# Two mixture-of-experts layers in a twelve-stage block: expert weights issued earlier, from two queues, and the layers' last steps rewritten

## The chip, the cores and the metric

The kernel runs on one core of a Trainium2 chip. TensorE (PE) multiplies matrices, VectorE (DVE), ScalarE (ACT) and GpSimd (POOL) do the rest, and SyncE (SP) issues DMAs; ACT can issue DMAs too, on a queue of its own. The metric is the device time of one launch in microseconds, as the median of several runs.

## The reference, cut to what matters

One sequence of 256 tokens with 1024 channels goes through an attention-and-convolution mixer, a feed-forward layer, a retention mixer, a second feed-forward layer, and then through this block (two layers: pooling and a mixture, latent attention and a mixture):

```python
def second_block(x, ...):
    x = x + pool_mixer(rms_norm_2(x, pool_norm[0]), ...)
    x = x + hier_moe(rms_norm_2(x, ffn_norm[0]), ...)
    x = x + mla_attention(rms_norm_2(x, attn_norm[0]), ...)
    x = x + hier_moe(rms_norm_2(x, ffn_norm[1]), ...)
    return rms_norm_2(x, final_norm)

def hier_moe(h, ...):          # top-1 of 4 groups, then top-2 of the 8 experts in it
    ...
    return (jax.nn.silu(xr @ w_gate[e]) * (xr @ w_up[e])) @ w_down[e]   # for each of 32 experts
```

Everything is float32. An expert has three matrices of 2 MB (gate, up, down), so that a mixture layer reads 96 x 2 MB = 201 MB, and every expert's matrices are read, whatever the routing.

## The kernel before, in words

The program is written by hand, engine by engine, with semaphores; nothing reorders it. All of an engine's instructions run in the order in which its block function (at the end) calls them.

**Weights.** A *unit* is 2 MB, 16 KB on each of 128 partitions. `ring` holds six units (`SLOTS`), and all weights of all layers go through it in turn: `units.load` waits until the semaphore `used` tells that the slot's last unit was consumed, then issues. A mixture layer has four more places (`extra`, `EX`), so that ten units (`WHEEL`) can be there at a time. Place k of `extra` may be in several pieces: `extra[0]` and `extra[1]` are one piece in `work`; `extra[2]` is `late` (12 KB a partition) and 4 KB of `work`; `extra[3]` is `xnT` (8 KB) and pieces of 6 KB and 2 KB of `work`. In a layer unit i goes to place i % 10: ring slots for 0 to 5, `extra` for 6 to 9.

**A mixture layer.** First the routing (`route_pe`, `route_dve`), then 16 pairs of experts (`pair_pe`, `pair_act`, `pair_dve`), 64 token places each. A pair takes six units: gate of the even and the odd expert (units 6s and 6s+1), up (6s+2, 6s+3), down (6s+4, 6s+5). PE works on both experts at once, half of its columns each, so that each of its three steps starts when *both* units are there. A step of gate, up or down is 32 or 64 matmul instructions at line 1832 or 1856. Between them: ACT's Silu (`sg`, line 1869), DVE's product `e_h` (line 1908), PE's transposes (line 1845), ACT's copy `e_hT` (line 1873), and, once in two pairs (`j == 1`), the gather of the next two pairs' tokens on PE (`fill_pe`, lines 1789 and 1790). The combination of the pair before (`combine_pe`) stands ahead of the down step. `give` adds 2 to `used` after each step.

**Loads of a layer.** `moe_load` runs on SP: six ring slots, then seven pieces of `extra`, in one order, some behind waits for other stages to leave the memory; then unit i from 10 on as soon as `used` tells that unit i - 10 was consumed. In SP's block function it stands behind the DMAs of two tables: `band` (waits for the last slab but one of the second feed-forward layer) and `rows` (waits for that layer's end).

**Ends.** The last pair of a layer gathers too, though no pair follows. The final norm's weights come as a 0.5 MB DMA (`final_in`), and the final scaling starts when both tiles' norms are there.

Of the kernel before, what the change touches and what calls it, by code (L numbers as in the profile page):

```python
# [14 lines left out]
P = 128  # L15
# [127 lines left out]
def build(nc, const, decay_in, band_in, params, rows, x_in, w_in, w_out, wq, wk, wv, wg, wo_r, w_up, w_down, pool_w, w_dkv, w_uk, w_uv,  # L143
# [6 lines left out]
    with ctx:  # L150
# [163 lines left out]
        slot_id, slot_gate = scratch(292, 1), scratch(293, 1)  # L314
        route_at = 5632
# [909 lines left out]
        def ret_dve(dve, units, link):  # L1225
# [32 lines left out]
            dve.wait_ge(E("decay_in"), 16)  # L1258
# [61 lines left out]
        def mla_load(units):  # L1320
# [411 lines left out]
        TOTAL = {"xg": 2 * N_PAIRS, "sel": N_PAIRS // 2, "xg_ps": 2 * N_PAIRS, "gu_ps": 2 * N_PAIRS, "sg": N_PAIRS, "h": N_PAIRS,  # L1732
# [24 lines left out]
        def more_steps(l):  # L1757
            return Steps(f"more{l}", 0, {"y_ps": 1})
# [62 lines left out]
        def pair_pe(pe, q, g, j, six, meanwhile=None, gathered=None):  # L1821
# [15 lines left out]
            if j == 1:  # L1837
                q.wait(pe, "sel", g + 1)
                for f, b in enumerate(FILLS):
                    if f >= 2:  # L1840
                        q.wait(pe, "xg", 4 * g + f - 1)
                    fill_pe(q, b, f)
# [8 lines left out]
            for n in range(2):  # L1851
                if n == 1:
                    q.wait(pe, "add", 4 * s)
                for c in range(4):
                    for e in range(2):
                        last = nc.tensor.matmul(PS[CAP * e:CAP * (e + 1), 2 + n, :], e_hT[:, c, CAP * e:CAP * (e + 1)],  # L1856
                                                part_of(w[e], c)[n], start=(c == 0), stop=(c == 3))
                last.then_inc(q["y_ps"], 1)
# [5 lines left out]
        def pair_act(act, q, g, j, meanwhile=None):  # L1864
# [397 lines left out]
```

## Time and profile before

| | us |
|---|---|
| median of 3 runs | 1860.55 (1856.47 to 1864.1) |
| the profiled execution, its own time | 1859.58 |
| its span in the trace | 1857.7 |
| first mixture layer, first gate step to last down step | 794.61 to 1245.50 |
| second mixture layer, the same | 1397.95 to 1845.14 |
| PE busy in the span | 91% |

Times below are microseconds from the start of the span. The two mixture layers take 898 of the 1857.7 us, and the rest is the four stages of the first block (to about 750), pooling, and latent attention (1248 to 1371). In the views an engine's name with a small q (SPq, ACTq) is its sequencer, which waits and issues DMAs.

### The profile page before, as it was taken

The page shows a single profiled execution, that of the slowest core. Times are in us where ns is not written, and L with a number is a line of the kernel's source. Part 1 is how long each engine was busy: PE and PEld are TensorE (multiplying, and loading weights), DVE is VectorE, ACT ScalarE, POOL GpSimd, SP SyncE. Part 2 cuts the span into 40 slices and gives each one's busy share as a digit, 9 for nine tenths or more (in the row PEclk, how much of TensorE's full clock was granted, in tenths as well). Part 3 has the DMA queues.
Part 4 walks back from the last instruction along what each step waited for, and adds up shares of the span by engine and source line. Part 5 has one row for each costly group of instructions (what it writes and reads, how often), then busy time and mean ns, then how long its engine had stood idle before and what let it go on. Part 6 is the DMA issues. An engine that isn't in the chain of part 4 may idle for free.

```text
span 1857.7 us, 22354 instructions
## 1 busy us (share of the span) xinstructions
PE 1694.0 (91%) x9108; PEld 1107.4 (60%) x9108; DVE 863.3 (46%) x1440; ACT 492.7 (27%) x758; POOL 46.4 (3%) x39
## 2 busy tenths in 40 slices
PE   6988999899998999799998888979889999898896
PEld 5867999897778999644443333436674344333343
DVE  3567777674657776623332223332462333231333
ACT  4445444443445444311000000012331101000101
POOL 0100000000000000300000000000020000000000
PEclk9999999999999999899999999999889999999999
DMA  9424656564434550899999999984367999999995
GB/s 372 161 68 137 204 196 190 173 196 167 136 128 166 184 178 23 365 407 426 425 425 425 425 425 425 426 365 181 115 249 304 424 425 426 424 427 424 426 425 221
DMA packets 114102, 542.86 MB, mean 292 GB/s; under 512 B 5344, under 2 KB 51552, under 8 KB 89056
## 3 DMA queue, kind: packets, MB, share of 16 engines
q1 hardware_dynamic: 113440, 539.25, 73.4%
q10 hardware_dynamic: 576, 2.41, 0.3%
q8 instruction: 61, 1.00, 0.2%
q14 instruction: 25, 0.20, 0.0%
HBM read 540.59 MB, written 1.05 MB: 292 GB/s over the span
## 4 chain that ended last, share of the span: by engine, by line
PE 70%; DMA 20%; DVE 5%; ACT 2%; issue 1%; POOL 0%; SPq 0%; DVEq 0%; POOLq 0%; ACTq 0%
PE PS L1832 13%; PE PS L629 12%; DMA ring<-w_up 11%; PE PS L630 11%; PE PS L631 11%; PE PS L1856 8%; DMA work<-w_up 8%; PE PS L1789 2%; PE PS L497 2%; PE PS L1790 2%; PE PS L1818 1%; PE PS L1817 1%; DMA ring<-even_w_in 1%; PE PS L1845 1%; DVE e_w_lo L662 1%
## 5 line engine op out<-in xcount | busy, mean ns | idle before, releaser
L1832 PE MATMUL PS<-ring,work 128*64 128x512 f32 x1280 | 286.7, 602 | 31.8 <-DMA ring<-w_up 23.6
L1832 PEld LDWEIGHTS PS<-ring,work 128*64 128x64 f32 x1280 | 98.4, 139 | 215.6 <-issue 215.3
L1908 DVE SCALAR_TENSOR_TENSOR work<-PS,small,work 128x512 f32<-128x512 f32 x32 | 24.0, 751 | 408.4 <-PE PS L1832 408.4
L1856 PE MATMUL PS<-ring,work 128*64 128x512 f32 x640 | 143.4, 601 | 1.6 <-ACT work L1873 1.6
L1832 PE MATMUL PS<-work 128*64 128x512 f32 x528 | 131.0, 606 | 11.5 <-DMA work<-w_up 9.3
L1886 DVE TENSOR_TENSOR y_lo<-PS,y_hi 128x512 fp32r<-128x512 f32 x64 | 44.3, 692 | 167.5 <-ACT y_hi L1879 167.5
L1873 ACT ACTIVATE work<-PS 128x512 f32<-128x512 f32 x32 | 19.1, 598 | 349.5 <-PE PS L1845 349.5
L1095 DVE TENSOR_TENSOR r_w_lo<-ring,r_w_hi 128x1024 fp32r<-128x1024 f32 x64 | 78.2, 1224 | 65.9 <-ACT r_w_hi L1088 64.7
L629 PE MATMUL PS<-f_x_hi,f_w_gate_hi 128*128 128x256 f32 x352 | 100.0, 284 | 5.4 <-DVE work L1030 3.5
L1879 ACT ACTIVATE y_hi<-PS 128x512 fp32r<-128x512 f32 x64 | 38.2, 597 | 249.1 <-PE PS L1856 249.1
L1088 ACT ACTIVATE r_w_hi<-ring 128x1024 fp32r<-128x1024 f32 x64 | 68.0, 1064 | 120.7 <-PE PS L631 120.7
L630 PE MATMUL PS<-f_x_lo,f_w_gate_hi 128*128 128x256 f32 x352 | 99.5, 283 | 0.0
L631 PE MATMUL PS<-f_x_hi,f_w_gate_lo 128*128 128x256 f32 x352 | 99.4, 282 | 0.0
L630 PE MATMUL PS<-f_x_lo,f_w_value_hi 128*128 128x256 f32 x352 | 98.8, 281 | 0.0
L629 PE MATMUL PS<-f_x_hi,f_w_value_hi 128*128 128x256 f32 x352 | 98.7, 281 | 0.0
L631 PE MATMUL PS<-f_x_hi,f_w_value_lo 128*128 128x256 f32 x352 | 98.7, 281 | 0.0
L1856 PEld LDWEIGHTS PS<-ring,work 128*64 128x64 f32 x640 | 45.6, 138 | 88.6 <-issue 88.6
L1832 PEld LDWEIGHTS PS<-work 128*64 128x64 f32 x528 | 45.5, 140 | 80.0 <-issue 80.0
L1893 DVE TENSOR_TENSOR x_res<-x_res,PS 128x512 f32<-128x512 f32 x128 | 79.4, 682 | 22.4 <-PE PS L1818 22.4
L1789 PE MATMUL PS<-sel,hs_hi 128*128 128x256 f32 x288 | 76.5, 305 | 1.5 <-DVE sel L1771 1.5
L1832 PE MATMUL PS<-late,work 128*64 128x512 f32 x144 | 67.2, 619 | 10.3 <-DMA work<-w_up 5.9
L976 ACT ACTIVATE work<-PS,work 128x256 f32<-128x256 f32 x88 | 40.7, 473 | 131.6 <-DVEq L1036 71.5
(323 smaller groups left out, 3591.7 us busy)
## 6 DMA issues: line engine op xcount, KB each, us to landing
ring<-w_gate SPq DMA_DIRECT2D x40, 2048.0 KB, 34.2
ring<-w_up SPq DMA_DIRECT2D x40, 2048.0 KB, 32.2
ring<-w_down SPq DMA_DIRECT2D x40, 2048.0 KB, 34.2
ring<-ffn_w_up SPq DMA_DIRECT2D x22, 2048.0 KB, 8.8
work<-w_gate SPq DMA_DIRECT2D x12, 2048.0 KB, 29.5
work<-w_down SPq DMA_DIRECT2D x12, 2048.0 KB, 33.7
work<-w_up SPq DMA_DIRECT2D x12, 2048.0 KB, 35.6
ring<-ffn_w_down SPq DMA_DIRECT2D x22, 1024.0 KB, 6.1
```

What stands on the lines that cost most here:

```text
L629: nc.tensor.matmul(dst, lhs[0], rhs[0], start=start, stop=False, skip_group_check=True)
L630: nc.tensor.matmul(dst, lhs[0], rhs[1], start=False, stop=False, skip_group_check=True)
L631: return nc.tensor.matmul(dst, lhs[1], rhs[0], start=False, stop=stop, skip_group_check=True)
L976: nc.scalar.activation(f_u[:, m, :], bank(4 + m)[:, 0:S], ACT.Copy, scale=f_cw[:, 3 * m + 2:3 * m + 3]).then_inc(E("ffn_t"), 1)
L1088: nc.scalar.activation(r_w[q % 3][0][:, :], raw_quarter(units, q), ACT.Copy).then_inc(E("q_round"), 1)
L1095: nc.vector.tensor_tensor(r_w[q % 3][1][:, :], raw_quarter(units, q), r_w[q % 3][0][:, :].bitcast(F32), ALU.subtract).then_inc(E("q_split" ...
L1789: nc.tensor.matmul(dst, hs_hi[:, t, c, :], sel[:, t, :], start=(t == 0), stop=False)
L1832: last = nc.tensor.matmul(PS[CAP * e:CAP * (e + 1), what, :], xg[:, c, at:at + CAP], chunk_of(w[e], c), start=(c == 0), stop=(c == DC - 1))
L1856: last = nc.tensor.matmul(PS[CAP * e:CAP * (e + 1), 2 + n, :], e_hT[:, c, CAP * e:CAP * (e + 1)], part_of(w[e], c)[n], start=(c == 0), sto ...
L1879: nc.scalar.activation(y_hi[:, n * BANK:(n + 1) * BANK], bank(2 + n), ACT.Copy).then_inc(q["y_hi"], 1)
L1886: nc.vector.tensor_tensor(y_lo[:, half], bank(2 + n), y_hi[:, half].bitcast(F32), ALU.subtract).then_inc(q["y_lo"], 1)
L1893: nc.vector.tensor_tensor(v, v, bank(COMBINE[n][t]), ALU.add).then_inc(q["add"], 1)
```

## The change

1. `band` and `rows` are issued by ACT, in its own order: ahead of norm 4 (the one before pooling). SP goes straight from the pooling weights to `moe_load`.
2. `moe_early`: the first unit of `extra[0]` and the smallest piece of `extra[3]` are issued ahead of the second feed-forward layer's weights, and for the second mixture between the fourth and the fifth of the attention's eight loads. In `moe_load` the places that come free earlier go first.
3. From unit 10 on SP issues only the even units (even experts). The odd ones are issued by ACT, inside `pair_act`, after it has itself seen a step end (`refill`).
4. The last pair doesn't gather (`gather_pe` is skipped; the rounds for overflowing experts, which don't run here, get their own). The layer's last two units come in two halves, and the last down step takes its channels in two halves.
5. The final norm's weights come as 4 KB, are spread over the partitions by eight matmuls into PSUM, and the final scaling of a tile waits for that tile's norm alone.

```diff
@@ norm_pe
-                pe.wait_ge(E("band_in"), 16)
+                pe.wait_ge(E("table_in"), 32)
@@ mla_load
             units.load(view(units.slot()[:, 0:2 * D], 2, D), w_uv.rearrange("(c p) n -> p c n", p=P))
+            meanwhile()
@@ pair_pe
-            if j == 1:
-                q.wait(pe, "sel", g + 1)
...
+            if j == 1 and not final:
+                gather_pe(pe, q, g)
...
+            for halves in ((0, 1), (2, 3)) if final else ((0, 1, 2, 3),):
+                if halves[0]:
+                    pe.wait_ge(E("last_half"), 32 * final)
+                for n in range(2):
+                    if n == 1:
+                        q.wait(pe, "add", 4 * s)
+                    for c in halves:
...
@@ pair_act
             q.wait(act, "gu_ps", 2 * s + 1)
             give(act, q)
+            if refill:
+                refill(1)
...
             nc.scalar.activation(e_hT, bank(6, 4, P), ACT.Copy).then_inc(q["hT"], 1)
+            if refill:
+                refill(3)
             for n in range(2):
                 q.wait(act, "y_ps", 2 * s + n + 1)
                 if n == 1:
                     give(act, q)
+                    if refill:
+                        refill(5)
@@ new
+        def moe_early(sp, l):
+            for k, i in ((0, 0), (3, 2)):
+                unit = SLOTS + k
+                extra_fill(sp, k, i, expert_source(l, 2 * (unit // 6), unit % 6))
...
+        def put_unit(eng, l, i):
+            src, r = expert_source(l, 2 * (i // 6), i % 6), i % WHEEL
+            if r < SLOTS:
+                n = moe_first(l) + i // WHEEL * SLOTS + r
+                dst, cut = ring[:, n % SLOTS, :], UNIT // 2 if i >= MOE_UNITS - 2 else UNIT
+                eng.dma_start(dst[:, 0:cut], src[:, 0:cut]).then_inc(loaded[n % SLOTS], 16)
+                if cut < UNIT:
+                    eng.dma_start(dst[:, cut:], src[:, cut:]).then_inc(E("last_half"), 16)
+            else:
+                for piece in range(len(extra[r - SLOTS])):
+                    extra_fill(eng, r - SLOTS, piece, src)
@@ moe_load
             for i in range(WHEEL, MOE_UNITS):
-                sp.wait_ge(used, first + i - WHEEL + 1)
...
+                if i % 2 == 0:
+                    sp.wait_ge(used, first + i - WHEEL + 1)
+                    put_unit(sp, l, i)
+                units.n += i % WHEEL < SLOTS
@@ moe_act
+                def refill(k):
+                    if 6 * s + k + WHEEL < MOE_UNITS:
+                        put_unit(act, l, 6 * s + k + WHEEL)
@@ SyncE's block
             ret_load(units)
+            moe_early(sp, 0)
             ffn_load(sp, units, 1)
             pool_load(units)
-            sp.wait_ge(E("ffn_d"), 1 + 2 * (N_SLABS - 1))
-            sp.dma_start(pl_band.rearrange("p a b -> p (a b)"), band_in).then_inc(E("band_in"), 16)
-            sp.wait_ge(E("ffn_ps"), 4 * NT)
-            sp.dma_start(late[:, 0:2 * D], rows[:, 0:2 * D]).then_inc(E("rows_in"), 16)
             moe_load(sp, units, 0)
...
-            mla_load(units)
+            mla_load(units, lambda: moe_early(sp, 1))
@@ ScalarE's block
             ffn_act(act, units, 1)
+            act.wait_ge(E("ffn_d"), 1 + 2 * (N_SLABS - 1))
+            act.dma_start(pl_band.rearrange("p a b -> p (a b)"), band_in).then_inc(E("table_in"), 16)
+            act.wait_ge(E("ffn_ps"), 4 * NT)
+            act.dma_start(late[:, 0:2 * D], rows[:, 0:2 * D]).then_inc(E("rows_in"), 16)
             norm_act(act, link, 4)
@@ VectorE's block
-            dve.wait_ge(E("n_rstd"), 9 * NT)
-            dve.wait_ge(E("final_in"), 16)
+            dve.wait_ge(E("fin_ps"), 1)
             for t in range(NT):
...
+                dve.wait_ge(E("n_rstd"), 8 * NT + t + 1)
```

The first place is ACT at the end of the second feed-forward layer. Before, the layer's last instruction (L993) is followed by norm 4's sums of squares over the four halves of x (L412), each of which waits for that half's addition alone (`ffn_add`):

```order
L993 ACTIVATE work<-work 128x512 [waits ffn_u]
L412 ACTIVATE hs,small<-x_res 128x512 [waits ffn_add]
L414 ACTIVATE small<-small 128x1 [waits act_link]
L412 ACTIVATE hs,small<-x_res 128x512 [waits ffn_add,act_link]
L416 ACTIVATE small<-small 128x1 [waits act_link]
```

The same place in the changed kernel:

```order
L2218 DMA work<-band 128x1536 [waits ffn_d]
L2220 DMA late<-rows 128x2048 [waits ffn_ps]
L413 ACTIVATE hs,small<-x_res 128x512 [waits ffn_add]
L415 ACTIVATE small<-small 128x1 [waits act_link]
L413 ACTIVATE hs,small<-x_res 128x512 [waits ffn_add,act_link]
L417 ACTIVATE small<-small 128x1 [waits act_link]
```

Two DMAs have come between, and the second waits for all of the layer's products (`ffn_ps`) before any square can start.

The second place is ACT in the pairs of the first mixture layer, here the second and the third pair (Silu, `e_hT`, and the two halves of `y_hi`). Before:

```order
L1869 ACTIVATE work<-PS 128x512 [waits moe_gu_ps,moe_h]
L1873 ACTIVATE work<-PS 128x512 [waits moe_hT_ps]
L1879 ACTIVATE y_hi<-PS 128x512 [waits moe_c_ps,moe_y_ps]
L1879 ACTIVATE y_hi<-PS 128x512 [waits moe_y_ps,moe_c_ps]
L1869 ACTIVATE work<-PS 128x512 [waits moe_gu_ps,moe_h]
```

The same stretch in the changed kernel:

```order
L1946 DMA work<-w_down 128x4096 [waits moe_gu_ps]
L1880 ACTIVATE work<-PS 128x512 [waits moe_h]
L1884 ACTIVATE work<-PS 128x512 [waits moe_hT_ps]
L1946 DMA xnT<-w_gate 128x2048
L1946 DMA work<-w_gate 128x1536
L1946 DMA work<-w_gate 128x512
L1894 ACTIVATE y_hi<-PS 128x512 [waits moe_c_ps,moe_y_ps]
L1963 DMA ring<-w_up 128x4096 [waits moe_y_ps]
L1894 ACTIVATE y_hi<-PS 128x512 [waits moe_c_ps]
```

One odd unit is issued ahead of the Silu, one behind `e_hT` (here the unit in three pieces), and one between the halves of `y_hi`.

The third place is SP's queue in the same layer, its refills from unit 10 on. Before:

```order
L1952 DMA ring<-w_down 128x4096 [waits used] x2
L1952 DMA ring<-w_gate 128x4096 [waits used] x2
L1952 DMA ring<-w_up 128x4096 [waits used] x2
L1937 DMA work<-w_down 128x4096 [waits used] x2
L1937 DMA late<-w_gate 128x3072 [waits used]
L1937 DMA work<-w_gate 128x1024
L1937 DMA xnT<-w_gate 128x2048 [waits used]
L1937 DMA work<-w_gate 128x1536
L1937 DMA work<-w_gate 128x512
```

And in the changed kernel:

```order
L1963 DMA ring<-w_down 128x4096 [waits used]
L1963 DMA ring<-w_gate 128x4096 [waits used]
L1963 DMA ring<-w_up 128x4096 [waits used]
L1946 DMA work<-w_down 128x4096 [waits used]
L1946 DMA late<-w_gate 128x3072 [waits used]
L1946 DMA work<-w_gate 128x1024
```

SP's ten units in 13 DMAs have become five units in 6 DMAs; the other five, in 7 DMAs, stand on ACT.

## Rows read from the trace of the kernel before

**Rows 1.** The page's DMA traffic in 40 equal slices, and its packets by size.

```profile
GB/s 372 161 68 137 204 196 190 173 196 167 136 128 166 184 178 23 365 407 426 425 425 425 425 425 425 426 365 181 115 249 304 424 425 426 424 427 424 426 425 221
DMA packets 114102, 542.86 MB, mean 292 GB/s; under 512 B 5344, under 2 KB 51552, under 8 KB 89056
```

**Rows 2.** Chain that ended last, in order of time (start us, us, what).

```profile
794.61 7.02 PE PS L1832 x32
...
821.82 13.73 PE PS L1832 x64
...
873.28 13.73 PE PS L1832 x64
...
1185.43 37.90 DMA ring<-w_up
1223.46 8.59 PE PS L1832 x32
1238.46 7.04 PE PS L1856 x32
...
1397.95 7.02 PE PS L1832 x32
...
1838.10 7.04 PE PS L1856 x32
```

**Rows 3.** SP's timeline around the end of the second feed-forward layer.

```profile
697.20 0.38 SPq L371 DMA_DIRECT2D ring<-pool_w  x1
...
750.17 0.34 SPq L2105 DMA_DIRECT2D late<-rows  x1
```

**Rows 4.** Busy time by stretch (engines, then PEclk, DMA share, GB/s).

```profile
754.00:756.00 2.00, 2.00 (x14) 1.83 (x13) 0.69 (x1) 0.00 (x0) 0.00 (x0) 1.00 1.00 422
...
1254.00:1256.00 2.00, 1.84 (x9) 1.84 (x10) 0.00 (x0) 0.00 (x0) 0.00 (x0) 0.50 0.06 19
...
1395.00:1400.00 5.00, 5.00 (x27) 3.52 (x27) 4.08 (x15) 1.68 (x4) 0.00 (x0) 0.78 0.00 0
```

**Rows 5.** ACT's timeline: a DMA issue, and norms 4 and 8.

```profile
348.30 0.34 ACTq L2153 DMA_DIRECT2D late<-decay  x1
...
751.72 0.29 ACT L416 ACTIVATE small<-small 128x1 f32<-128x1 f32 x1
...
1847.48 0.63 ACT L412 ACTIVATE hs<-x_res 128x512 f32<-128x512 f32 x1 [1.35 <-DVE x_res L1893]
...
1851.15 0.29 ACT L416 ACTIVATE small<-small 128x1 f32<-128x1 f32 x1
```

**Rows 6.** PE's timeline at the start of norms 4 and 6.

```profile
753.48 0.70 PE L470 MATMUL PS<-work,hs 128*128 128x256 f32 x2 [3.34 <-DVE hs L442]
...
1254.16 3.46 PE L479 MATMUL PS<-tables,hs 128*128 128x128 f32 x16 [5.91 <-DVE hs L442]
```

**Rows 7.** DMA queues from 6 to 9 us (q10 ACT's, q1 SP's): packets, MB.

```profile
q10 hardware_dynamic: 156, 0.94, 76.8%
q1 hardware_dynamic: 145, 0.29, 25.9%
```

**Rows 8.** Timeline of the second mixture's last pair, PE and DVE.

```profile
1831.61 0.39 PE L1789 MATMUL PS<-sel,hs_hi 128*128 128x256 f32 x1
1831.81 0.75 DVE L1908 SCALAR_TENSOR_TENSOR work<-PS,small,work 128x512 f32<-128x512 f32 x1 [17.04 <-PE PS L1832]
...
1835.59 0.65 PE L1845 MATMUL PS<-tables,work 128*128 128x128 f32 x4
```

**Rows 9.** Timeline of the final norm, POOL and DVE.

```profile
1850.58 0.57 POOL L436 TENSOR_TENSOR small<-small,tables 128x1 f32<-128x1 f32 x1 [464.98 <-ACT small L416]
...
1852.11 2.48 DVE L2209 SCALAR_TENSOR_TENSOR hs<-x_res,small,late 128x1024 f32<-128x1024 f32 x2 [2.87 <-POOL small L436]
```

**Rows 10.** SP's refills of ring slots: ns min/median/max of an issue; landing.

```profile
L1952 SPq DMA_DIRECT2D ring<-w_up x36: 327/636/8778, 821.9 to 1789.3; - x36
...
DMA to landing us min/median/max: 7.9/33.9/41.6
```

More of the change, by code:

```diff
@@ L1317, in pool_pe, with mla_load @@
             units.n += 1
-        def mla_load(units):
+        def mla_load(units, meanwhile):
             units.load(view(units.slot()[:, 0:DC * 320], DC, 320), w_dkv.rearrange("(p c) n -> p c n", c=DC))
@@ L1757, in more_steps @@
         def more_steps(l):
-            return Steps(f"more{l}", 0, {"y_ps": 1})
+            return Steps(f"more{l}", 0, {"y_ps": 1, "sel": 1, "xg_ps": 4, "xg": 4})
         def behind(s):
@@ L1819, in combine_pe, with gather_pe, pair_pe @@
                                      stop=True).then_inc(q["c_ps"], 1)
-        def pair_pe(pe, q, g, j, six, meanwhile=None, gathered=None):
+        def gather_pe(pe, q, g):
+            q.wait(pe, "sel", g + 1)
+            for f, b in enumerate(FILLS):
+                if f >= 2:
+                    q.wait(pe, "xg", 4 * g + f - 1)
+                fill_pe(q, b, f)
+        def pair_pe(pe, q, g, j, six, meanwhile=None, gathered=None, final=0):
             s = 2 * g + j
@@ L1850, in pair_pe @@
             q.wait(pe, "hT", s + 1)
[L1851 to L1858, printed above, removed]
+            for halves in ((0, 1), (2, 3)) if final else ((0, 1, 2, 3),):
[5 more added lines that the diff above has]
+                    for c in halves:
+                        for e in range(2):
+                            last = nc.tensor.matmul(PS[CAP * e:CAP * (e + 1), 2 + n, :], e_hT[:, c, CAP * e:CAP * (e + 1)],
+                                                    part_of(w[e], c)[n], start=(c == 0), stop=(c == 3))
+                    if halves[-1] == 3:
+                        last.then_inc(q["y_ps"], 1)
         def give(eng, q):
@@ L1862, in give, with pair_act @@
                 eng.sem_inc(used, 2)
-        def pair_act(act, q, g, j, meanwhile=None):
+        def pair_act(act, q, g, j, meanwhile=None, refill=None):
             s = 2 * g + j
@@ L1898, in pair_dve @@
                 rest_dve(dve, q, s - 1)
-            if j == 0:
+            if j == 0 and not ends:
                 select(dve, link, q, g)
@@ L1908, in pair_dve @@
             v.scalar_tensor_tensor(e_h, bank(1), slot_gate, sg, ALU.mult, ALU.mult).then_inc(q["h"], 1)
-            if j == 1:
+            if j == 1 and not ends:
                 for f, b in enumerate(FILLS):
@@ L2001, in moe_pe @@
             for s in range(N_PAIRS):
-                pair_pe(pe, q, s // 2, s % 2, lambda k: unit(6 * s + k), *(() if s else (spread_rows, gathered)))
+                pair_pe(pe, q, s // 2, s % 2, lambda k: unit(6 * s + k), *((None, None) if s else (spread_rows, gathered)),
+                        final=(l + 1) * (s == N_PAIRS - 1))
             combine_pe(pe, q, N_PAIRS - 1)
@@ L2013, in again @@
                     pair_pe(pe, more, g, j, lambda k: ring[:, k, :])
+                pe.wait_ge(more["sel"], 1)
+                for f, b in enumerate(FILLS):
+                    if f >= 2:
+                        pe.wait_ge(more["xg"], f - 1)
+                    fill_pe(more, b, f)
+                pe.wait_ge(more["xg"], 4)
                 for j in range(2):
@@ L2067, in moe_dve @@
             for s in range(N_PAIRS):
-                pair_dve(dve, link, q, s // 2, s % 2, l, None if s else lambda: q.first(dve, "y_hi", 1))
+                pair_dve(dve, link, q, s // 2, s % 2, l, None if s else lambda: q.first(dve, "y_hi", 1), s >= N_PAIRS - 2)
             rest_dve(dve, q, N_PAIRS - 1)
@@ L2075, in moe_dve @@
                 link2 = Chain(dve, more["links"])
+                select(dve, link2, more)
+                for f, b in enumerate(FILLS):
+                    dve.wait_ge(more["xg_ps"], f + 1)
+                    fill_dve(more, l, b, f)
                 for j in range(2):
@@ L2135, in _ @@
             moe_pe(pe, units, 1)
+            pe.wait_ge(E("rows_in"), 32)
+            for j in range(DC):
+                last = nc.tensor.matmul(bank(4 + j // 4)[:, j % 4 * P:(j % 4 + 1) * P], ident[0:DC, j:j + 1].to_broadcast([DC, P]), fin,
+                                        start=True, stop=True)
+            last.then_inc(E("fin_ps"), 1)
         @block.scalar
```

56 lines of the change are left out of this document (27 added, 29 removed).

## The prediction, as recorded before the result

> **What bounds the kernel now.** I read the page's DMA slices first. From 743 us on, a slice moves 424 to 427 GB/s wherever a mixture layer runs [rows 1]; before that, in the four stages of the first block, 130 to 200 are usual. So the mixtures are bound by their weights and the rest by PE and its helpers. A unit of 2.097 MB takes 2.097 / 0.4255 = 4.93 us, a pair of six 29.6 us. The chain shows where this bound begins and ends [rows 2]: from 821.82 to 873.28 PE does two pairs in 51.5 us, 25.7 each, without waiting, and lives on the ten units that were there. Later the chain goes through transfers (DMA ring<-w_up). PE's pairs cost 3.9 us less than their weights, so that once the stock is gone only three things count in a layer: when the first refill can be issued (the first gate step has to end), the pace of 84 to 86 more units, and what PE must still do when the last units land.
>
> At the layer's end the last odd up unit lands at 1185.43 + 37.90 = 1223.33; the up step follows at once, 8.59 us, and the down step begins at 1238.46, 5 us after its own weights (two units, 9.9 us, behind the up unit: 1233.2). So the last pair is PE's.
>
> **The change, part by part.** The sum is made against the profiled execution (1859.58 us, 1.0 us under the median of the runs, 1860.55).
>
> *SP's early start.* SP issues the pooling weights at 697.20 and then stands until 750.17 for the two tables [rows 3]; the slice there moves 23 GB/s [rows 1]. Without that wait five ring slots fill as the feed-forward layer frees them. The first mixture then starts like the second one, which has all ten units there and idle DMA engines at 1395 to 1400 [rows 4]. What that is worth is the difference of the two layers as they are [rows 2]: 1238.46 + 7.04 - 794.61 = 450.9 against 1838.10 + 7.04 - 1397.95 = 447.2, so **-3.7 us**, not the 53 us that SP stood: ten places are all there are. The early 2.25 MB change nothing by themselves. Before the second feed-forward layer they go into light traffic [rows 1], and in the attention they only finish sooner what was finished before 1395 anyway. Their price is 5.3 us of later attention weights, which PE's attention steps would have to wait for; bounds 0 and 5.3, and I take 0, since the chain has no transfer between 1250 and 1395.
>
> *ACT's new wait.* The tables' wait moves to ACT, ahead of norm 4. Before, the squares of the four halves of x follow the additions one by one, and the last ends at 751.72 + 0.29 = 752.0 [rows 5]. Now all four stand behind the wait that ended at 750.17 [rows 3] and two issues, of which the second comes after it (0.34 us for an issue on ACT). Four halves without waiting take 1851.15 + 0.29 - 1847.48 = 4.0 us at norm 8 [rows 5]. They end at 750.17 + 0.34 + 4.0 = 754.5: **+2.5 us**. POOL, DVE and PE are queued behind these squares and nothing covers them: PE sits idle 3.34 us there already [rows 6]. Its idle time grows to 5.8 us, and at norm 6, after 5.91 us of it [rows 6], the granted clock is 0.50 (1.2 GHz) at 1254 to 1256, while after the 3.34 us it stayed at 1.00 (2.4 GHz) [rows 4]. Some 3 us of PE work at half speed, as long as the transposes at norm 6, lose **+1.5 us** (between 0 and 2.5, if 5 us go so).
>
> *No gather in the last pair.* In the second mixture the gather's matmuls start at 1831.61, the product e_h is ready at 1831.81 + 0.75 = 1832.56, and its transposes wait behind the gather until 1835.59 [rows 8]. They could start at 1832.65: 2.9 us a layer, **-5.9 us** for both. The cover: the down weights must be there 2.4 us behind the transposes; they land about then (the up step began 7.0 us ahead of the gather, at 1824.6, so 1834.5 against 1835.1), and in halves the first is there 4.9 us sooner. So the halves themselves are worth nothing as long as both queues keep step.
>
> *The final scaling.* The first tile's rstd is ready at 1850.58 + 0.57 = 1851.15, and DVE starts at 1852.11, when the second is ready too [rows 9]. Both tiles move by **-0.9 us**. The eight matmuls have 5 us of idle PE to run in.
>
> *Two queues.* No row has two queues with 16 KB packets. The nearest is the start, where both had work: in 3 us ACT's queue moved 156 packets of 6 KB and SP's 145 of 2 KB [rows 7]. They take turns packet by packet, and bytes go by packet size. In the mixtures a packet is a unit's run of up to 16 KB in a partition (of 114102 packets 25046 are of 8 KB or more, and 192 units x 128 partitions are 24576 [rows 1]). The even units of ten have six packets a partition (four of 16 KB, 12 and 4), the odd ones seven (four of 16, 8, 6 and 2). While ACT's unit of three pieces goes through, SP gets three packets, up to three whole units: two more than its share; it gives one back in its own two pieces. So odd experts fall behind by about one unit in ten, until SP runs out of free places; there are nine such rounds. That costs no bandwidth: bytes and end of the transfers stay. But PE needs both experts of a step. When SP is two units or more ahead, the last three odd units come alone: down at the end T, up at T - 4.9, gate at T - 9.9. In one queue it is the *up* unit that lands at T - 9.9. The last gate step, 7.02 us [rows 2], then begins where the up step began, so **+7.0 us** a layer. PE will also wait longer at a time in the middle; already now the up step behind such a wait takes 8.59 instead of 7.04 us, so I add 1.0: **+16 us** for both layers. Bounds: 0 (the queues keep step) and 14 us a layer (a lag of two steps). I take the middle, since the packet counts of rows 7 are nearly equal though the sizes differ threefold.
>
> Here the Trainium skill speaks against any effect: "DMA: Bandwidth & Descriptors", section "Issuing engines are not separate DMA queues", says that transfers from several issuing engines run on the same 16 DMA engines and interleave, and that issuing from two saves only the sequencer's time. By that alone this term would be 0 and the sum -6.5 us; by the rows it is 16. That the queues interleave rows 7 agree with (156 packets beside 145); what it does to a step that needs both, no row shows.
>
> *Sum:* -3.7 + 2.5 + 1.5 - 5.9 - 0.9 + 16 = +9.5, and 1859.58 + 9.5 = 1869.1 in a profiled execution, **1870 us** against the median.
>
> **Rivals.**
>
> *The queues keep step.* Odd and even units land together, because whichever queue runs out of free places lets the other catch up before the layer ends. For it: SP can't run ahead further than five places. Against: rows 7. The sum without the 16 is -6.5: 1854 us. The Trainium skill's rule above says the same of the pace.
>
> *Two queues raise the pace* (the other side). Starting one transfer while another runs could fill gaps. One per cent is 86 x 4.93 x 0.01 = 4.2 us a layer. On top of -6.5, a gain of 0.4% already brings more than 0.5% of the time; 2% gives 1860.55 - 6.5 - 17 = 1837. PE would allow 13% (25.7 against 29.6). Against: no full slice passes 427 GB/s [rows 1], and with both queues rows 7 add up to 1.23 MB in 3 us, 410.
>
> *The issue itself stalls, and now on ACT.* An issue takes 0.33 us on SP, but up to 8.8 in the mixtures [rows 10]. SP can stand; on ACT the Silu, e_hT and y_hi are queued behind it, and DVE's product waits for the Silu. The step after covers 7 us of a stall, so the longest costs about 2.5 us with the Silu's 0.6; a third of 20 waiting pairs would add 17 to the 1870: 1887. Against: with a median landing of 33.9 us [rows 10], seven units were in flight on the one queue, and ACT's can't hold more than five.
>
> **How the numbers follow.** Lag: 0.58, around 1870, 1862 to 1880 with its bounds. Keeping step: 0.20, 1851 to 1858. Higher pace: 0.12, 1830 to 1851. Stalls on ACT: 0.10, 1880 to 1895. 0.5% is 9.3 us, about what the runs can tell (their own spread is 7.6): faster means under 1851.2, slower over 1869.9. Faster: 0.12, the higher pace. Slower: the stalls and a little over half of the lag, 0.43. The rest, 0.45, within. The range 1852 to 1883 leaves out the higher pace and half of the stalls; the likeliest case's own is 1862 to 1880.
>
> **What would show it.** Right: odd units' landings (ACT's issues) drift behind the even ones by 10 us or more in a layer, and DMA still moves 425 GB/s; the last gate step starts where the up step starts now, and the first mixture takes as long as the second, about 452 us; norm 4's last square ends 2.5 us later behind the last addition, and PE's clock falls there; the transposes of the last pair follow the product within 0.1 us. Wrong: even and odd land within 2 us of each other at the end; a layer at 444 us (step kept) or under 440 (pace); ACT's DMA rows longer than 2 us with Silus late behind them.

## The result, and the profile after

The changed kernel takes 1873.88 us (median of 8 runs, 1867.11 to 1880.1), the kernel before, in the same series, 1858.52 (8 runs, 1854.36 to 1864.1). The ratio, which is not the quotient of the two medians, is 1.0071, 95% interval 1.0056 to 1.0085: slower by 0.7%, 13.2 us. The two medians lie 15.4 us apart; in the series of the experiments below the kernel before had medians of 1860.1 to 1860.6 us, and over these the changed kernel is 13.3 to 13.8. The profiled execution took 1876.74 us, with a span of 1874.9, so its rows add up to 2.9 us more than the median.

First the page's slices and queues, as in [rows 1]:

```profile
GB/s 372 156 68 135 202 201 207 160 209 138 184 135 158 201 179 240 197 316 424 424 426 425 426 425 426 424 345 193 119 176 333 424 422 427 426 426 425 425 426 145
q1 hardware_dynamic: 96320, 356.53, 49.7%
q10 hardware_dynamic: 18144, 184.61, 23.5%
```

The mixtures still move 422 to 427 GB/s. The slice that moved 23 GB/s, while SP stood, moves 240. A third of the bytes now goes through ACT's queue (q10), and the pace is the same with one queue or two.

The page's DMA issues show what is not the same (number of issues, size, median us from issue to landing):

```profile
ring<-w_gate SPq DMA_DIRECT2D x22, 2048.0 KB, 18.4
ring<-w_up SPq DMA_DIRECT2D x22, 2048.0 KB, 13.7
ring<-w_down SPq DMA_DIRECT2D x20, 2048.0 KB, 15.6
ring<-w_gate ACTq DMA_DIRECT2D x18, 2048.0 KB, 34.4
ring<-w_up ACTq DMA_DIRECT2D x18, 2048.0 KB, 35.1
ring<-w_down ACTq DMA_DIRECT2D x16, 2048.0 KB, 37.3
```

With one queue the median was 33.9 us [rows 10]. Now the even experts' units (SP's rows, which also hold the first six units of each layer) need 14 to 18 and the odd ones 34 to 37. They are not issued so far apart: in the first mixture an odd up or down unit follows its even one within 0.05 us, an odd gate unit within 4.6. What the two queues moved from 860 to 960 us, while the lag grew (DMA view: packets, MB, share of the DMA engines):

```profile
q1 hardware_dynamic: 1824, 22.40, 52.8%
q10 hardware_dynamic: 1834, 20.12, 47.8%
```

Both got nearly the same number of packets, and SP's, the larger ones on average, carried 2.3 MB more, a little over one unit. From 960 to 1060 us it is 1770 packets with 21.55 MB beside 2023 with 21.01: the lead hardly grows any more. At the end of the first mixture, a window of the DMA view with the last six units (the down units in halves):

```profile
ring<-w_gate SPq DMA_DIRECT2D x1, 2048.0 KB, 20.5
ring<-w_gate ACTq DMA_DIRECT2D x1, 2048.0 KB, 34.4
ring<-w_up SPq DMA_DIRECT2D x1, 2048.0 KB, 14.1
ring<-w_up ACTq DMA_DIRECT2D x1, 2048.0 KB, 30.3
ring<-w_down SPq DMA_DIRECT2D x2, 1024.0 KB, 13.7
ring<-w_down ACTq DMA_DIRECT2D x2, 1024.0 KB, 26.9
```

The up units of this pair were issued within 0.05 us of each other, and the odd one lands 16 us after the even one. PE needs both. The last piece of the odd down unit of the pair before, issued by ACT at 1180.48 (DMA view), and the PE timeline of the end of the layer:

```profile
work<-w_down ACTq DMA_DIRECT2D x1, 256.0 KB, 40.1
```

```profile
1220.68 0.61 PE L1864 MATMUL PS<-late,work 128*64 128x512 f32 x1 [2.52 <-issue]
...
1227.57 13.93 PE L1841 MATMUL PS<-ring,work 128*64 128x512 f32 x64
...
1242.44 0.75 PE L1850 MATMUL PS<-tables,work 128*128 128x128 f32 x4 [0.94 <-DVE work L1923]
...
1244.96 7.09 PE L1864 MATMUL PS<-ring,work 128*64 128x512 f32 x32
```

That piece lands at 1220.6. The down step of the pair before the last waits until 1220.68, and from there PE works without a wait for weights: gate and up in one piece from 1227.57, the transposes right behind the product (without the gather that stands between them in [rows 8]), the down step at 1244.96. So it is not the layer's last weights that set its end, but the odd down unit of the pair before: the last wait is that of 1220.68. It is a near thing. The odd gate, up and down units of the last pair land at 1226.4, 1231.3 and 1236.2; without the earlier wait the gate unit would have held the last gate step until 1226.4, 1.1 us less.

At norm 4, ACT's timeline, PE's first row, and a window of 5.2 us (the column before the last two is the granted clock):

```profile
750.52 0.34 ACTq L2220 DMA_DIRECT2D late<-rows  x1
750.90 0.63 ACT L413 ACTIVATE hs<-x_res 128x512 f32<-128x512 f32 x1 [11.90 <-PE PS L632]
...
754.58 0.29 ACT L417 ACTIVATE small<-small 128x1 f32<-128x1 f32 x1
```

```profile
756.34 1.22 PE L471 MATMUL PS<-work,hs 128*128 128x256 f32 x2 [5.86 <-DVE hs L443]
```

```profile
756.30:761.50 5.20, 5.16 (x16) 4.44 (x17) 0.69 (x1) 0.00 (x0) 0.00 (x0) 0.50 0.01 3
```

The squares start behind the two issues and end at 754.87 instead of 752.0 [rows 5] (the layer ahead of them ends 0.3 us later in this profile); PE's idle time is 5.86 instead of 3.34 us [rows 6], and behind it the clock is at 1.2 GHz for 5 us.

The end of the program, timeline of all engines, then the source line of PE's branch around the overflow rounds (number of executions, ns least, median and most, first and last start), and the window of the eight products:

```profile
1865.37 0.57 POOL L437 TENSOR_TENSOR small<-small,tables 128x1 f32<-128x1 f32 x1 [469.43 <-ACT small L417]
...
1865.57 3.78 PE L2191 MATMUL PS<-small,tables 8*128 8x128 f32 x16 [2.62 <-issue]
...
1869.39 2.47 DVE L2271 SCALAR_TENSOR_TENSOR hs<-x_res,small,PS 128x1024 f32<-128x1024 f32 x2 [5.36 <-PE PS L2191]
```

```profile
L2049 PEldq COMPARE_BRANCH  x2: 3333/5068/6802, 1254.2 to 1862.2; - x2
```

```profile
1865.50:1869.40 3.90, 3.78 (x16) 3.48 (x16) 0.01 (x1) 0.70 (x3) 1.00 (x2) 0.50 0.02 4
```

The first rstd is there at 1865.94, but DVE waits until 1869.39 for the eight products that spread the final weights. These wait for PE's sequencer, which needs 3.33 us for the branch, and then take 3.78 us at a granted clock of 0.50.

### The profile page after: what moved, and what is told of

The parts are those of the page before. It is cut to its first block, busy times and chain, and to the rows that moved or that the text cites. A ratio compares the mean times of both kernels' runs of the same rounds, so it can differ in the third digit from the quotient of the medians.

```text
span 1874.9 us, 22242 instructions
## 1 busy us (share of the span) xinstructions
PE 1696.7 (90%) x9060; PEld 1109.0 (59%) x9060; DVE 854.1 (46%) x1422; ACT 492.6 (26%) x758; POOL 46.5 (2%) x39
## 4 chain that ended last, share of the span: by engine, by line
PE 72%; DMA 17%; DVE 5%; ACT 2%; issue 2%; POOL 0%; ACTq 0%; DVEq 0%; SPq 0%
PE PS L1841 16%; PE PS L630 11%; PE PS L631 11%; PE PS L632 11%; PE PS L1864 9%; DMA work<-w_up 9%; DMA ring<-w_up 6%; PE PS L498 2%; DMA work<-w_gate 2%; PE PS L1791 2%; PE PS L1792 1%; PE PS L1819 1%; PE PS L1820 1%; PE PS L1850 1%; DMA ring<-even_w_in 1%
## 5 line engine op out<-in xcount | busy, mean ns | idle before, releaser
L1841 PE MATMUL PS<-ring,work 128*64 128x512 f32 x1280 | 280.4, 593 | 10.6 <-DMA ring<-w_up 7.7
L1864 PE MATMUL PS<-ring,work 128*64 128x512 f32 x640 | 141.7, 595 | 1.6 <-ACT work L1884 1.6
L1841 PE MATMUL PS<-late,work 128*64 128x512 f32 x144 | 73.3, 665 | 38.0 <-DMA work<-w_up 30.2
L1884 ACT ACTIVATE work<-PS 128x512 f32<-128x512 f32 x32 | 19.1, 598 | 323.5 <-PE PS L1850 323.5
L1880 ACT ACTIVATE work<-PS 128x512 f32<-128x512 f32 x32 | 19.1, 597 | 202.5 <-PE PS L1841 150.4
```

What stands on the lines that cost most here:

```text
L1841: last = nc.tensor.matmul(PS[CAP * e:CAP * (e + 1), what, :], xg[:, c, at:at + CAP], chunk_of(w[e], c), start=(c == 0), stop=(c == DC - 1))
```

## The experiments

Eleven kernels, ten of them edits or copies of the two above, and one that joins what came out best. The table holds their stages, read from PE's timeline: idle time before norm 4; from norm 4's first matmul to the pooling's first; each mixture from the start of its first gate step to the end of its last down step; norm 6 to the second mixture's first gate step; and from the last down step to the end of the span (which is read to 0.1 us).

```
                  idle  norm 4  mix 1   norm 6  mix 2   end    median us (runs)
before            3.34  6.43   450.94   143.72  447.23  12.59  1858.52 (8)
before, again     3.34  8.10   447.20   144.57  448.31  12.58  1858.36 (1)
after             5.86  9.12   451.60   146.89  452.22  14.71  1873.88 (8)
after, again      5.85  7.94   451.80   143.85  451.78  14.60  1868.61 (1)
one_queue         5.85  7.80   444.35   146.94  444.48  14.81  1859.11 (12)
two_queues_only   3.34  9.16   457.44   147.65  455.12  12.26  1874.01 (6)
swapped           5.85  7.93   452.62   143.71  452.49  14.74  1873.99 (6)
equal_packets     5.85  7.94   447.89   147.00  447.30  14.44  1863.07 (12)
gather_back       5.86  7.99   446.82   147.50  447.50  14.31  1864.54 (12)
rows_behind       3.34  9.16   451.67   143.55  452.09  14.69  1872.04 (5)
final_ahead       5.86  7.91   454.10   147.02  454.15  11.48  1873.83 (6)
one_queue_final   5.85  7.82   444.98   146.44  445.82  11.62  1854.72 (9)
mended            3.34  6.44   445.55   143.85  443.67  11.42  1851.21 (6)
```

The ratios below are to the kernel before in the series of these runs.

**one_queue.**

```diff
             for i in range(WHEEL, MOE_UNITS):
-                if i % 2 == 0:
-                    sp.wait_ge(used, first + i - WHEEL + 1)
-                    put_unit(sp, l, i)
+                sp.wait_ge(used, first + i - WHEEL + 1)
+                put_unit(sp, l, i)
...
-                pair_act(act, q, s // 2, s % 2, None if s else take_rows, refill)
+                pair_act(act, q, s // 2, s % 2, None if s else take_rows)
```

> The changed kernel with all refills of both mixture layers issued by SP in the order of the units, and none by ACT; everything else of the change stays. Lag theory (two queues take turns packet by packet, the odd units have 7 packets where the even have 6, and the odd fall behind): the units land in order again, the last gate step begins 7 us earlier in each layer, so the mixtures take 451.5 - 7.5 = 444 and 452.2 - 7.5 = 445 us, and the whole 1873.9 - 15 = 1859 us (1855 to 1863), the same as the kernel before. Rival (two queues are harmless and the mixtures are longer for another reason, such as the clock or the weights in halves): the mixtures stay at 450 to 452, 1871 to 1877.

1859.11 us, ratio 0.9994 (0.9982 to 1.0006): the loss is gone. The mixtures take 444.35 and 444.48, which is 7.25 and 7.74 us less than with two queues. The end of the second mixture (PE timeline):

```profile
1814.04 7.09 PE L1841 MATMUL PS<-ring,work 128*64 128x512 f32 x32 [0.47 <-DMA ring<-w_gate]
...
1823.85 7.09 PE L1841 MATMUL PS<-ring,work 128*64 128x512 f32 x32 [2.73 <-DMA ring<-w_up]
...
1834.40 7.09 PE L1864 MATMUL PS<-ring,work 128*64 128x512 f32 x32
```

Here the gate step begins 417.0 us into the layer; PE waits once more, for the up unit, and everything behind is its own work.

**two_queues_only.** The reverse: the kernel before with `refill` in `pair_act` and `if i % 2 == 0` in `moe_load`, and nothing else of the change.

```diff
+                if i % 2 == 0:
+                    sp.wait_ge(used, first + i - WHEEL + 1)
+                    put_unit(sp, l, i)
...
+                pair_act(act, q, s // 2, s % 2, None if s else take_rows, refill)
```

> The kernel before with nothing changed but the issuing queue of the refills: even units by SP, odd units by ACT at the same places as in the change. Lag theory: odd units land 10 us or more behind the even ones at the end of a layer, each layer 7 to 8 us longer (451 to 458.5, 447 to 454.5), 1858.5 + 15 = 1874 us (1869 to 1878). Rival (two queues harmless): 1855 to 1862. A second rival, that the lag needs the early start or the halves: under 5 us longer, 1859 to 1864.

1874.01 us, ratio 1.0066 (1.0050 to 1.0082): the second queue alone costs what the whole change costs. Its mixtures take 457.44 and 455.12, 6.5 to 10.2 us more than in the two profiles of the kernel before. At the end of the first the odd gate unit lands 18.5 us behind the even one, the odd up unit 16.3.

**swapped.** `if i % 2 == 1` for SP, and `refill(0)`, `refill(2)`, `refill(4)` for ACT.

```diff
-                if i % 2 == 0:
+                if i % 2 == 1:
...
-                refill(1)
+                refill(0)
```

> The changed kernel with the roles exchanged: ACT issues the even units (6 packets in each partition per ten units), SP the odd ones (7). Packet theory: the odd units still fall behind, now SP's, by 10 us or more at a layer's end; the time stays within 4 us of the change, 1870 to 1877. Queue theory (ACT's transfers come second whatever they are): the even units fall behind, the odd ones are ahead; the same time, so the landings decide, not the time.

1873.99 us, ratio 1.0073 (1.0059 to 1.0087). The last units of the first mixture, the same view as above:

```profile
ring<-w_gate SPq DMA_DIRECT2D x1, 2048.0 KB, 38.4
ring<-w_gate ACTq DMA_DIRECT2D x1, 2048.0 KB, 15.8
ring<-w_up SPq DMA_DIRECT2D x1, 2048.0 KB, 29.9
ring<-w_up ACTq DMA_DIRECT2D x1, 2048.0 KB, 13.7
```

Now SP's transfers are the slow ones. It is the odd units that fall behind, on whichever queue they are: those with seven packets a partition in ten units, against six. From 860 to 960 us the queues again got nearly the same number of packets, 1817 on ACT's with 22.25 MB and 1822 on SP's with 20.24. The queue theory falls.

**equal_packets.** One even place is filled by two transfers of 8 KB a partition, so that both queues have seven.

```diff
-        extra = [(area(BEYOND, UNIT),),
+        extra = [(area(BEYOND, UNIT // 2), area(BEYOND + UNIT // 2, UNIT // 2)),
...
-            for k, i in ((0, 0), (3, 2)):
+            for k, i in ((0, 0), (0, 1), (3, 2)):
```

> The changed kernel with one even place of the ten (the whole extra place) filled by two transfers of 8 KB a partition instead of one of 16, so that both queues have 7 packets a partition in ten units; same bytes, still two queues. Packet theory: even and odd units land within 4 us of each other to the end, the mixtures take 444 to 447 us, the whole 1873.9 - 14 = 1860 us (1856 to 1864). Queue theory (two queues or ACT's queue as such): the lag of 10 us or more stays, 1870 to 1877.

1863.07 us, ratio 1.0011 (1.0003 to 1.0020): one more packet for the even units takes back 11 of 15 us, with two queues and the same bytes. The two queues from 860 to 960 us, and the last units of the first mixture:

```profile
q1 hardware_dynamic: 2041, 21.30, 50.5%
q10 hardware_dynamic: 2071, 21.09, 50.1%
```

```profile
ring<-w_gate SPq DMA_DIRECT2D x1, 2048.0 KB, 34.8
ring<-w_gate ACTq DMA_DIRECT2D x1, 2048.0 KB, 36.0
ring<-w_up SPq DMA_DIRECT2D x1, 2048.0 KB, 31.2
ring<-w_up ACTq DMA_DIRECT2D x1, 2048.0 KB, 35.4
```

Equal numbers of packets now carry equal bytes. Some 3 us a layer stay, and the mixtures are longer than the 444 to 447 us expected. In the second mixture the last gate step starts like this (PE timeline):

```profile
1824.36 15.65 PE L1841 MATMUL PS<-ring,work 128*64 128x512 f32 x64 [2.75 <-DMA ring<-w_gate]
```

That is 421.1 us into the layer, 4.1 later than with one queue; the up step then follows without its wait of 2.73 us. What sets the end is the odd up unit, which lands 430.1 and 428.6 us into the two layers, with one queue 426.6 and 426.7. While it finishes, SP's queue is already at the down units behind it: in the last 4.2 us before it lands in the first mixture SP's queue moves 0.75 of 1.70 MB, in the last 2.8 us in the second 0.57 of 1.18. With one queue both down units still come behind the odd up unit; here part of the even one has gone ahead of it. So the packets explain most of the lag, and the sharing of two queues the rest; in the second mixture a lower clock helps (a mean of 0.89 over the row above, which takes 13.93 us at 1.00).

**gather_back.** One queue, with the gather in the last pair again (the diff leaves out one_queue's edit, DVE's part of the gather and the counts).

```diff
...
-            if j == 1 and not final:
+            if j == 1:
                 gather_pe(pe, q, g)
...
```

> The changed kernel with one queue (all refills by SP) and with the gather put back into the last pair of each layer, between the up step and the transposes; the halves of the last down weights stay. If leaving it out was worth 2.9 us a layer: mixtures of 447.2 us instead of 444.4, and 1859.1 + 5.8 = 1865 us (1862 to 1868). Rival (the down step waits for its weights, so the gather is covered and the 2.8 us between the mixtures of the kernel before and of the one-queue kernel are the halves'): mixtures of 444 to 445, 1857 to 1861.

1864.54 us, ratio 1.0028 (1.0015 to 1.0040), 5.4 us over one_queue; the mixtures are 2.47 and 3.02 longer. The end of the first (PE timeline; the gather's 32 matmuls stand between the second and the third row):

```profile
1224.69 7.09 PE L1841 MATMUL PS<-ring,work 128*64 128x512 f32 x32 [2.72 <-DMA ring<-w_up]
...
1231.71 0.39 PE L1791 MATMUL PS<-sel,hs_hi 128*128 128x256 f32 x1
...
1235.70 0.65 PE L1850 MATMUL PS<-tables,work 128*128 128x128 f32 x4
...
1238.13 7.09 PE L1864 MATMUL PS<-ring,work 128*64 128x512 f32 x32
```

From the up step to the down step it is 13.44 us, in one_queue 10.55. The halves of the last units are in this kernel too and bring nothing of their own: its second mixture takes as long as before's (447.50 against 447.23 and 448.31).

**rows_behind.** In the changed kernel ACT waits for the feed-forward layer's end and issues `rows` behind norm 4's squares.

```diff
-            act.wait_ge(E("ffn_ps"), 4 * NT)
-            act.dma_start(late[:, 0:2 * D], rows[:, 0:2 * D]).then_inc(E("rows_in"), 16)
-            norm_act(act, link, 4)
+            def rows_issue():
+                act.wait_ge(E("ffn_ps"), 4 * NT)
+                act.dma_start(late[:, 0:2 * D], rows[:, 0:2 * D]).then_inc(E("rows_in"), 16)
+
+            norm_act(act, link, 4, rows_issue)
```

> The changed kernel, except that ACT waits for the end of the feed-forward layer and issues the two rows behind norm 4's squares instead of ahead of them (the band's issue stays ahead). If that wait is what made norm 4 late: PE is idle there 3.3 us instead of 5.86, so -2.5 us, and another 1.3 if PE's granted clock stays at 1.00 behind the shorter wait: 1873.9 - 3 = 1871 us (1868 to 1873). Rival (the squares wait for DVE's additions anyway, and the idle time is the new order of ACT's work in the feed-forward layer): 5.8 us idle as before, 1872 to 1876. Second rival: the rows, landing 2 us later, hold DVE's bias product and so the pooling: the gain is given back, 1873 to 1876.

1872.04 us, ratio 1.0066 (1.0053 to 1.0079), 1.8 under the change, too little for the medians alone. PE's idle time decides, with the window behind it:

```profile
755.25 1.22 PE L471 MATMUL PS<-work,hs 128*128 128x256 f32 x2 [3.34 <-DVE hs L443]
```

```profile
755.20:759.20 4.00, 3.94 (x12) 3.38 (x13) 0.69 (x1) 0.00 (x0) 0.00 (x0) 0.50 0.55 225
```

The 2.5 us are back, and the clock fell all the same, so that the 1.3 us that the shorter wait was to save there did not come.

**final_ahead.** The eight products stand ahead of the last pair.

```diff
             for s in range(N_PAIRS):
+                if l == 1 and s == N_PAIRS - 1:
+                    final_rows(pe)
                 pair_pe(pe, q, s // 2, s % 2, lambda k: unit(6 * s + k), *((None, None) if s else (spread_rows, gathered)),
...
-            pe.wait_ge(E("rows_in"), 32)
-            for j in range(DC):
...
-            last.then_inc(E("fin_ps"), 1)
```

> The changed kernel, except that PE makes the eight products that spread the final weights ahead of the last pair's gate step, instead of behind the layer's last branch. If PE's branch (3.3 us) and the half-speed products behind it hold the final scaling: DVE starts when the first rstd is there, and from the last down step to the end it takes 14.7 - 3.4 = 11.3 us, 1873.9 - 3.4 = 1870.5 us (1868 to 1873). Rival (DVE's own branch, or the scaling from the two PSUM banks, takes the time): 14 to 15 us there, 1872 to 1876.

1873.83 us, ratio 1.0071 (1.0054 to 1.0087): the time missed. The end is 11.48 us, near the 11.3 expected, and DVE waits for the norm:

```profile
1867.38 2.47 DVE L2279 SCALAR_TENSOR_TENSOR hs<-x_res,small,PS 128x1024 f32<-128x1024 f32 x2 [2.02 <-POOL small L437]
```

But both mixtures are 2 us longer in this profile. In the second it is the products themselves (PE timeline):

```profile
1835.03 2.05 PE L2015 MATMUL PS<-small,tables 8*128 8x128 f32 x16
1837.00 3.22 PE L1841 MATMUL PS<-ring,work 128*64 128x512 f32 x14
```

They stand where PE, with two queues, runs through without a wait, so nothing covers them: the last gate step starts 429.6 us into the layer, in the changed kernel 427.7. That takes back 2.0 of the 3.2 us gained at the end. The first mixture holds no edit; there the last wait lies two pairs earlier (7.19 us for an odd gate unit, until 1172.99), and why it came out so in this profile stays open. With one queue PE does wait in the last pair, so one more:

**one_queue_final.** The edits of one_queue and final_ahead together.

> One queue and the final products ahead of the last pair, with ACT's wait ahead of norm 4's squares left as in the change. With both queues the median did not show the 3.2 us that the profile shows at the end, because both mixtures of that profile were 2 us longer, of which the first holds no edit. If that is chance, one queue shows the gain: from the last down step to the end 11.4 us instead of 14.8, mixtures 444 to 446, and 1859.1 - 3.3 = 1855.8 us (1854 to 1858). Rival (the products ahead of the last pair cost what they bring, by delaying its gate step): the second mixture 447 or more, 1858 to 1861.

1854.72 us, ratio 0.9969 (0.9956 to 0.9981), 4.4 under one_queue; the end is 11.62 us and the second mixture 445.82. Behind the products PE still waits 0.20 us for the gate and 1.00 for the up unit, so here the waits cover them. The second mixture is 1.3 us longer than in one_queue because its units land later (the last up unit 428.05 us into the layer, against 426.70). The end is 3.2 us shorter.

**after_again and before_again.** Both kernels unchanged, profiled once more.

> The changed kernel itself, profiled once more. If the 3 us that the attention took longer in the changed kernel's profile (146.9 us from norm 6 to the first gate step, against 143.7 before) are the chance of when PE's granted clock falls, the same program shows 143.5 to 144 or 146.9 to 147.7 again, and no other value; it can't show that they are the change's unless before shows 143.7 alone. Norm 4: idle time 5.85 us and a granted clock of 0.50 behind it, 7.8 to 9.2 us to the pooling.

> The kernel before, profiled once more. Chance theory: the attention takes 143.5 to 144 or 146.9 to 147.7 us, and norm 4, behind 3.34 us of idle time, 6.4 or 9.2 us to the pooling. If the early pieces for the second mixture cost the attention its 3 us, this shows 143.7.

The attention took 143.85 us in the changed kernel this time, and 144.57 in the one before, a value between the two that were expected; so is norm 4's 8.10 us there. The same stretch of the changed kernel, windows of the first and of the second profile:

```profile
1261.08:1407.97 146.89, 133.11 (x560) 101.72 (x560) 65.31 (x179) 46.87 (x113) 15.70 (x10) 0.85 0.41 157
```

```profile
1256.57:1400.42 143.85, 128.65 (x561) 97.86 (x561) 65.21 (x176) 46.84 (x113) 15.68 (x10) 0.88 0.43 162
```

Same instructions, PE 4.5 us busier at a granted clock of 0.85 than at 0.88, and DMA traffic 5 GB/s apart: the 3 us are the clock's, and not the change's. Over all thirteen profiles the stage goes with its mean granted clock: 0.85 in the seven that took 146.4 to 147.7 us, 0.87 to 0.90 in the six that took 143.6 to 144.6.

**mended.** One queue, `rows` behind the squares, products ahead of the last pair: the diffs above together.

> One queue, the rows behind norm 4's squares, and the final products ahead of the last pair, together: the early start, the layer ends without gather and the mended final scaling, without the three losses. If the terms add: 1859.1 - 3 - 3.4 = 1852.7 us (1850 to 1855), a ratio of 0.996 to the kernel before. Rival (the gains overlap, or the clock takes them back elsewhere): 1856 to 1861.

1851.21 us, ratio 0.9961 (0.9947 to 0.9975). This is the fastest of the thirteen, 0.4% under the kernel before. Its products run at 1804.23 for 2.05 us, where PE then still waits 0.19 us for the last gate unit, and the end reads:

```profile
1839.08 0.57 POOL L437 TENSOR_TENSOR small<-small,tables 128x1 f32<-128x1 f32 x1 [459.84 <-ACT small L417]
...
1839.75 2.47 DVE L2281 SCALAR_TENSOR_TENSOR hs<-x_res,small,PS 128x1024 f32<-128x1024 f32 x2 [2.02 <-POOL small L437]
```

## Why the prediction was right, and where not

The sign, the place and the main term were right: 1870 us were forecast, 1873.88 measured, inside the likeliest case's 1862 to 1880, and the lag of the odd experts is the cause. The chances were less sure of it: a change within 0.5% had 0.45, a slower kernel 0.43. Term by term:

*Two queues: +16 forecast, +15.0 measured* (after less one_queue: 451.60 - 444.35 and 452.22 - 444.48; the medians differ by 14.8). The mechanism is the one forecast: the queues get equal numbers of packets (1824 and 1834 while the lag grew), six against seven are needed for ten units, and bytes follow the packet sizes. Swapping the roles moved the lag to the other queue and evening the packets took most of it away. As forecast, the end of the transfers did not move (435.8 and 436.1 us into the mixtures, 436.5 and 436.6 with one queue), the last three odd units land alone, the gate unit 9.8 and the up unit 4.9 us ahead of that end, and the last gate step starts where the up step starts with one queue (427.1 and 427.7 against 426.7 and 426.8). The 1.0 us a layer that was added for longer waits in the middle is hardly there: 7.25 and 7.74 are the gate step's 7.0 and a little. And the step that waits last lies one earlier than forecast: not the last gate step but the down step before it (1220.68), from which PE then ran through. The Trainium skill's rule that was weighed against this term, that transfers from several issuing engines only interleave, holds for the pace, 422 to 427 GB/s. Another section of the same page of the Trainium skill, "DMA: Bandwidth & Descriptors", "Queues, rings and completion order", says that each DMA engine takes turns between its queues packet by packet. By the trace's count of packets it agrees (1824 beside 1834, and 1817 beside 1822 when swapped); whether the page means the same packets no run here shows, and no sum above needs it.

*No gather: -5.9 forecast, -5.5 measured* (gather_back less one_queue). Right, with the halves worth nothing, as forecast.

*ACT's new wait: +2.5 forecast, +2.5 measured.* All eight profiles with the wait ahead of the squares have 5.85 or 5.86 us of idle time, all five without it 3.34.

*The clock behind it: +1.5 forecast, about +0.2 measured.* From norm 4 to the pooling the eight with the long wait take 7.80 to 9.12 us, mean 8.06. But behind 3.34 us of idle time the clock fell as well in three profiles of five (8.10, 9.16, 9.16, beside 6.43 and 6.44; mean 7.86), and with such a scatter 0.2 can't be told from nothing. What a fall costs is about as forecast, 1.4 to 2.7 us over the 6.43; that the change brings it about is not. The step that failed is the comparison of two windows of one profile [rows 4, 6], from which I took the length of the idle time as the cause.

*SP's early start: -3.7 forecast, -0.4 to -4.1 measured* (gather_back's first mixture, 446.82, against before's two profiles, 447.20 and 450.94). The difference between the two layers of one execution was taken for the price of loading late. In the second profile of the kernel before it isn't there: 447.20 and 448.31. There the last of the ten units lands 9.49 us and the first refill 15.05 us after the first gate step began, and in gather_back, where the ten were long there, the first refill lands at 15.10: loading late lost nothing. In the first profile the last of the ten lands at 11.63 and the first refill at 16.66, so there it lost 1.6 us; another 1.5 of the 3.7 are the up step of 8.59 us in [rows 2] over its usual 7.09. The times side with the lower end: gather_back has ACT's wait, the clock and the final scaling, 4.8 us together, and the early start, and its ratio is worth 5.2. (The bound of 5.3 us on the early pieces takes 2.25 MiB for MB and should be 5.5; it entered no sum.)

*The final scaling: -0.9 forecast, +2.1 measured.* "The eight matmuls have 5 us of idle PE to run in" is the step that failed. PE is idle there because its sequencer is in the branch. That branch was in the trace before, 3.4 us at 1847.4, as an instruction of PE's sequencer that no busy time shows:

```profile
L2007 PEldq COMPARE_BRANCH  x2: 3407/4924/6442, 1247.7 to 1847.4; - x2
```

Nor were the products priced at the 0.50 that was granted: at 1.00, in mended, they take 2.05 us instead of 3.78. The Trainium skill, "Advanced Engine Details and Errata", section "Control Flow Timing", gives about 108 ns for a compare-and-branch. For this branch the trace doesn't agree: 3.3 to 7.9 us. ACT's and DVE's branches around their own parts of the same rounds take 0.05 to 0.07 us in the same profiles, so the comparison is not what takes so long; what PE's branch waits for, the size of the block it jumps over or something else, no run here shows.

With the middle of the early start the terms add to 15.0 - 5.5 + 2.5 + 0.2 - 2.2 + 2.1 = +12.1; with its lower end, -0.4, to +13.9. The ratio's 1.0071 is +13.2. That the sum came so near is in part luck: with that middle the terms are off by -1.0, +0.4, 0, -1.3, +1.5 and +3.0 us in this order, and of the errors +2.6 is left. The remaining 3 us of the profiled execution, in the attention, are the chance of that profile.

The rivals: the queues didn't keep step (odd units 16 us behind), two queues didn't raise the pace, and ACT's issues didn't stall (0.33 to 0.47 us in the mixtures, one of 0.76).

## What to carry to other kernels

Two streams that a step needs together belong in one queue, in the order of use: here a second queue added no bandwidth to a pace of 425 GB/s, and six packets against seven made one stream lead the other by 16 us. Before work is moved into an engine's idle time, ask what the engine does there: PE's branch of 3.33 us isn't busy time, but the products behind it started only at its end. And a difference of 3 us between two stages of one profile is no price until a second profile of the same program shows it.

## What the runs showed of the hardware

- Six against seven packets in ten units were enough for median landing times of 14 to 18 us on SP's queue and 34 to 37 on ACT's. One added packet brought 29 to 34 on SP's and 35 to 38 on ACT's.
- From 860 to 960 us, while the lag grew, the two queues got packets in nearly equal numbers, whatever their sizes (1824 and 1834, 1817 and 1822, 2041 and 2071).
- PE's branch around the overflow rounds, which are not executed, took 3.3 to 3.9 us behind the second mixture and 6.2 to 7.9 behind the first, in all thirteen profiles; ACT's and DVE's took 0.05 to 0.07.
- The attention, with the same PE instructions in every kernel, took 143.6 to 147.7 us over thirteen profiles, by the clock that was granted in it (0.85 to 0.90); one program alone took 146.89 and 143.85.
- With one queue the longest refill issue of a mixture stood for 7.3 to 10.6 us on SP; with two none took over 0.9 us.
